# Reordering two attention stages of a two-layer diffusion trunk on one core

**Profile.** How to read it: one execution, slowest core, us unless ns; L and a number is a source line. 1 busy time by engine, 2 the same in 40 slices (tenths; PEclk the granted TensorE clock), 3 DMA queues, 4 the chain that set the end, 5 groups by cost and what they waited for, 6 DMA issues and landing times.

```text
span 1771.1 us, 21584 instructions
## 1 busy us (share of the span) xinstructions
PE 1673.0 (94%) x8858; PEld 1151.4 (65%) x8859; DVE 786.2 (44%) x949; ACT 667.2 (38%) x736; POOL 262.4 (15%) x98
## 2 busy tenths in 40 slices
PE   5999897999999989996999999999999999999998
PEld 3566486778887868665665655666655666666664
DVE  3147635122223257346545454464544645434443
ACT  4222525112222255444445343353434533343432
POOL 0100001001011002001222122221212301111210
PEclk9999999999999999998999999999999999999999
DMA  9783731552222224024799999999999999899992
GB/s 385 292 305 120 278 126 56 182 190 95 96 95 105 73 84 144 24 75 140 294 409 409 406 401 409 409 409 404 403 409 409 409 392 375 296 350 349 362 364 95
DMA packets 158056, 470.66 MB, mean 266 GB/s; under 512 B 8473, under 2 KB 34178, under 8 KB 151298
## 3 DMA queue, kind: packets, MB, share of 16 engines
q1 hardware_dynamic: 154754, 463.28, 69.1%
q10 hardware_dynamic: 3200, 5.96, 1.0%
HBM read 468.13 MB, written 1.07 MB: 265 GB/s over the span
## 4 chain that ended last, share of the span: by engine, by line
PE 78%; DMA 5%; ACT 5%; POOL 4%; DVE 4%; issue 2%; SPq 0%; DVEq 0%; ACTq 0%
PE PS L329 15%; PE PS L331 14%; PE PS L330 14%; PE PS L2368 7%; PE PS L2383 4%; POOL low L310 4%; ACT high L301 3%; PE PS L2564 3%; PE PS L2303 3%; PE PS L2305 2%; PE PS L2304 2%; DMA raw<-in_moe_w_in_dram 2%; PE PS L1943 2%; PE PS L2553 2%; DVE low L310 1%
## 5 line engine op out<-in xcount | busy, mean ns | idle before, releaser
L310 DVE TENSOR_TENSOR low<-raw,high 128x2048 fp32r<-128x2048 f32 (+3 forms) x171 | 352.1, 2064 | 298.7 <-ACT high L301 298.3
L301 ACT ACTIVATE high<-raw 128x2048 fp32r<-128x2048 f32 (+2 forms) x171 | 323.5, 1893 | 415.3 <-PE PS L331 263.7
L329 PE MATMUL PS<-high,ah 128*128 128x512 f32 (+2 forms) x918 | 367.6, 400 | 17.8 <-DVE al L491 5.5
L330 PE MATMUL PS<-low,ah 128*128 128x512 f32 (+2 forms) x918 | 356.7, 389 | 0.0
L331 PE MATMUL PS<-high,al 128*128 128x512 f32 (+2 forms) x918 | 356.5, 388 | 0.0
L310 POOL TENSOR_TENSOR low<-raw,high 128x1024 fp32r<-128x1024 f32 (+2 forms) x56 | 179.2, 3199 | 1074.0 <-ACT high L301 1060.1
L329 PEld LDWEIGHTS PS<-high,ah 128*128 128x128 f32 x918 | 173.8, 189 | 93.4 <-issue 39.4
L331 PEld LDWEIGHTS PS<-high,al 128*128 128x128 f32 x918 | 173.7, 189 | 35.9
L330 PEld LDWEIGHTS PS<-low,ah 128*128 128x128 f32 x918 | 174.2, 190 | 31.5
L329 PE MATMUL PS<-ah,high 128*128 128x512 f32 x368 | 144.5, 393 | 1.7 <-DVE low L310 1.7
L331 PE MATMUL PS<-ah,low 128*128 128x512 f32 x368 | 143.3, 389 | 0.0
(11 more groups left out here) (394 smaller groups left out, 1854.5 us busy)
## 6 DMA issues: line engine op xcount, KB each, us to landing
raw<-in_moe_w_in_dram SPq DMA_DIRECT2D x150, 1024.0 KB, 13.6
raw<-in_moe_w_out_dram SPq DMA_DIRECT2D x75, 1024.0 KB, 12.0
raw<-in_ada_w_dram SPq DMA_DIRECT2D x48, 1024.0 KB, 8.7
X<-in_moe_w_in_dram SPq DMA_DIRECT2D x28, 1024.0 KB, 13.9
ah_behind<-in_moe_w_in_dram SPq DMA_DIRECT2D x25, 1024.0 KB, 13.6
raw<-in_ffn_w_in_dram SPq DMA_DIRECT2D x22, 1024.0 KB, 5.3
al_behind<-in_moe_w_in_dram SPq DMA_DIRECT2D x21, 1024.0 KB, 14.4
al_behind<-in_moe_w_out_dram SPq DMA_DIRECT2D x16, 1024.0 KB, 12.9
```

Of the source, the lines that this page charges most:

```text
L301: act.activation(high[n % SPL][:, 0:width], buf[:, 0:width], ACT.Copy).then_inc(high_made, 1)
L310: eng.tensor_tensor(low[n % SPL][:, c0:c1], buf[:, c0:c1], high[n % SPL][:, c0:c1].bitcast(F32), ALU.subtract).then_inc(low_made[n % SPL], 1)
L329: pe.matmul(o, sh, mh, start=start, stop=False)
L330: pe.matmul(o, sh, ml, start=False, stop=False)
```

**Timings so far.**

| | before |
|---|---|
| time, median of 3 runs | 1771.96 us (1768.17 to 1775.12) |
| profiled execution, its time | 1772.95 us |
| its span in the trace | 1771.1 us |
| TensorE matmul busy | 1673.0 us, 94% of the span |
| VectorE, ScalarE, GpSimd busy | 786.2, 667.2, 262.4 us |
| TensorE idle for VectorE or ScalarE, 100 to 480 us, first attention lines | 3.8 us before transposes, 1.9 us before values, 1.6 us before the output blocks |
| TensorE busy, five stretches of 10 us from 170 to 220 us | 7.94, 8.88, 8.39, 8.59, 8.18 us |
| TensorE busy, six stretches of 10 us from 730 to 790 us | 9.31, then 10.00 in each |
| granted TensorE clock, 170 to 180 and 220 to 230 us | 0.83 of full speed |

**Computes.**

```python
def block_attention(q, k, v, scale):            # per block of 128 queries
    sc = jnp.einsum('bqhgd,bthd->bhgqt', q_blk, k) * scale
    p = jax.nn.softmax(sc, axis=-1)
    return jnp.einsum('bhgqt,bthd->bqhgd', p, v)

def chunk_spatial_gating(u, v, norm_g, ws, bs): # 4 groups of 128 columns, chunks of 128 tokens
    u = jax.nn.gelu(u)
    v = jax.nn.gelu(v)
    vc = rms_norm(v, norm_g)                    # per group, then in chunks
    mixed = jnp.einsum('gij,bnjgc->bnigc', ws, vc) + bs.T[:, :, None]
    return u * mixed

# layer 0, 256 latent and 256 context tokens, width 1024
u, v, q, k, val = jnp.split(h @ w_in, cuts, axis=-1)    # w_in: 1024 x 2048
# q, k: rms_norm per head of 128, then rotary; 4 query heads, 2 key heads
y = jnp.concatenate([chunk_spatial_gating(u, v, ...), block_attention(q, k, val)]) @ w_out
# then a dense SwiGLU

# layer 1, 256 latent queries, 512 keys, 8 heads
q = concat([q_nope (128), q_rope (64)]); k = concat([k_nope (128), k_rope (64, shared)])
y = block_attention(q, k, v, scale) @ w_o
# then top-2-of-8 SwiGLU experts
```

**Change tried.** Layer 0, before its first attention: the token mixing is issued inside the last projection chunk, into four banks instead of two; the copies of the q and k/value chunks out of PSUM go block by block (`part_done`) instead of after the whole chunk; the norm of k is made in two halves; transposes of q and of the gated u alternate two by two; the last conditioning product comes after the transposes of k.

First attention: the splits of three output-weight units are made at other steps and in halves; a head's values come before the step's transposes; the output products of block 0 over the first two units stand inside the tail of the attention, and the rest of the first two units goes by blocks and not by units.

Second attention: tiles go by pairs of heads. The four 128-row and 64-row score products of two tiles are issued as the two 128-row ones, then the two 64-row ones, one from partitions 0 to 63 and one from 64 to 127. The three output blocks that stood at steps 12, 14 and 16 stand behind the last scores. VectorE's order of work changes in the same way as the others' and is left out below.

```diff
+        def half_high(act, n, part):
+            u = slot(n)
+            cols = slice(part * (UNIT // 2), (part + 1) * (UNIT // 2))
+            act.wait_ge(raw_loaded[u % RAW], 16 * (u // RAW + 1))
+            act.wait_ge(unit_used, n - SPL + 1)
+            last = act.activation(high[n % SPL][:, cols], raw[u % RAW][:, cols], ACT.Copy)
+            if part:
+                last.then_inc(high_made, 1)
+
+        def half_low(dve, n, part):
+            if makers(n) == 2:
+                if part:
+                    vector_low(dve, n)
+                return
+            cols = slice(part * (UNIT // 2), (part + 1) * (UNIT // 2))
+            dve.wait_ge(high_made, n + 1)
+            last = dve.tensor_tensor(low[n % SPL][:, cols], raw[slot(n) % RAW][:, cols],
+                                     high[n % SPL][:, cols].bitcast(F32), ALU.subtract)
+            if part:
+                last.then_inc(low_made[n % SPL], 1)
...
-        HIGH_AT = [[5, 7, 15], [9, 11, 13]]
-        LOW_AT = [[6, 8, 17], [10, 12, 14]]
+        HIGH_AT = [2, 3, 6, 7, 10, 11]
+        LOW_AT = [4, 5, 8, 9, 12, 13]
+        SPLIT_AT = [1, 3, 5]
+
+        def att_place(a, i):
+
+            if a == 0:
+                return i // 2, i % 2
+            return i // 4 * 2 + i % 2, i // 2 % 2
...
+            def pair_scores(c):
+                for i in (2 * c, 2 * c + 1):
+                    h, b = att_place(a, i)
+                    if i >= 2:
+                        pe.wait_ge(m["exp"], i - 1)
+                    pe.matmul(PS[:, i % 2, :], qnT[:, h, b * P:(b + 1) * P], knT[:, h, :], start=True, stop=False)
+                for i in (2 * c, 2 * c + 1):
+                    h, b = att_place(a, i)
+                    r = slice(64 * (h % 2), 64 * (h % 2) + 64)
+                    pe.matmul(PS[:, i % 2, :], qrT[r, h // 2, b * P:(b + 1) * P], krT[r, :],
+                              start=False, stop=True).then_inc(m["scored"], 1)
...
+                pe.wait_ge(m["pt"], 2 * h + 2 if a == 0 else h // 2 * 4 + 3 + h % 2)
...
+            if a:
+                for c in range(PAIRS_OF_HEADS):
+                    if c >= 3:
+                        values(c - 3)
+                    pair_scores(c)
+                    if c:
+                        turn(2 * c - 2)
+                        turn(2 * c - 1)
+                values(5)
+                step(0)
+                turn(14)
+                turn(15)
+                step(1)
+                values(6)
+                values(7)
+                step(2)
+                return
+            for i in range(n):
+                scores(i)
+                step(i)
+                if i >= 4 and i % 2 == 0:
+                    values((i - 4) // 2)
+                if i == 2:
+                    pe.wait_ge(s["cat_low"], 4)
+                if i >= 2:
                     turn(i - 2)
-                if i >= 3 and (i - 3) % 2 == 1:
-                    values((i - 3) // 2)
+            turn(n - 2)
+            values(n // 2 - 2)
+            after(0)
+            turn(n - 1)
+            after(1)
+            values(n // 2 - 1)
...
+            if a:
+                for c in range(PAIRS_OF_HEADS):
+                    if c >= 3:
+                        upper(c - 3)
+                    exp(2 * c)
+                    if c:
+                        copy(2 * c - 2)
+                    exp(2 * c + 1)
+                    if c:
+                        copy(2 * c - 1)
+                    if c in SPLIT_AT:
+                        between(SPLIT_AT.index(c))
+                upper(5)
+                copy(14)
+                copy(15)
+                upper(6)
+                upper(7)
+                return
...
-                act.wait_ge(unit_used, end)
                 for b in range(NB):
+                    if ch < 2 or b == NB - 1:
+                        act.wait_ge(unit_used, end)
+                    else:
+                        act.wait_ge(s["part_done"], 3 * (ch - 2) + b + 1)
+                    if ch == 3 and b == NB - 1:
+                        act.wait_ge(s["gn_ms"], 3)
+                        act.activation(sc[:, 96:100], sc[:, 96:100], ACT.Sqrt).then_inc(s["gn_root"], 1)
...
+            def cat_move(g):
                 act.wait_ge(s["cat_turned"], g + 1)
                 act.activation(ahk[:, g, :], PS[:, 2 + g, :], ACT.Copy).then_inc(s["cat_high"], 1)
+
+            for j in (0, 2):
+                for h in (j, j + 1):
+                    qk_move(h)
+                for g in (j, j + 1):
+                    cat_move(g)
+            act.wait_ge(s["gn_ms"], 4)
+            act.activation(sc[:, 100:104], sc[:, 100:104], ACT.Sqrt).then_inc(s["gn_root"], 1)
+            gates_out(0, 4, 7)
             for h in range(4, 6):
                 qk_move(h)
-            att_act(act, 0, lambda j: split_high(act, N_ABOUT + j))
+            att_act(act, 0, lambda j: half_high(act, N_ABOUT + j // 2, j % 2))
...
-            mean_squares(qg, 16)
+            mean_squares(qg, 16, s["q_copied"])
...
+            def key_squares(j):
+                b2, c4 = slice(2 * j, 2 * j + 2), slice(96 + 4 * j, 100 + 4 * j)
+                dve.wait_ge(s["kv_copied"], 2 * j + 2)
+                link(dve.tensor_tensor(sq[:, b2], kv4[:, b2], kv4[:, b2], ALU.mult))
+                link(dve.tensor_reduce(kss[:, b2], sq[:, b2], AXX, ALU.add))
+                dve.tensor_scalar(sc[:, c4], sc[:, c4], 1.0 / P, EPS, ALU.mult, ALU.add).then_inc(s["gn_ms"], 1)
+
+            def key_roots(j):
+                dve.wait_ge(s["gn_root"], 3 + j)
+                link(dve.reciprocal(sc[:, 112 + 4 * j:116 + 4 * j], sc[:, 96 + 4 * j:100 + 4 * j]))
+
+            dve.wait_ge(s["qn_ready"], 1)
+            key_squares(0)
+            key_roots(0)
             for b in range(NB):
+                if b == LB:
+                    key_squares(1)
+                    cat_lower(0, 1)
+                    key_roots(1)
...
+                        elif kh and ch >= 2:
+                            last.then_inc(s["part_done"], 1)
+                        if ch == 3 and (kh, b) == (0, 1):
+                            mix_tokens()
...
+            pe.wait_ge(s["qn_ready"], 1)
+            pe.wait_ge(s["gated"], NB)
+            for h in range(2):
+                qk_turn(h)
+            for g in range(2):
+                cat_turn(g)
+            for h in range(2, 4):
+                qk_turn(h)
+            pe.wait_ge(s["kv_copied"], NB)
+            for g in range(2, 4):
+                cat_turn(g)
+            pe.wait_ge(s["gate_cols"], 1)
+            pe.transpose(PS[0:32, 7, 0:P], gcol[:, 0:32], ident).then_inc(s["gate_turned"], 1)
+            for a in range(24, 31):
                 ada(a, 6)
             pe.wait_ge(s["kn_ready"], 1)
-            pe.wait_ge(s["gate_rows"], 1)
             for h in range(4, 6):
                 qk_turn(h)
+            ada(31, 6)
+            pe.wait_ge(s["gate_rows"], 1)
             pe.wait_ge(s["qk_ready"], 6)
...
-            att_pe(pe, 0, conditioning)
-            pe.wait_ge(att[0]["low"], 8)
-            pe.wait_ge(s["cat_low"], 4)
...
+            def beginnings(b):
+                for j in range(2):
+                    last = about_block(j, b)
+                    if b == NB - 1:
+                        last.then_inc(unit_used, 1)
+
+            def first_rows(part):
+                if part == 0:
+                    for j in range(2):
+                        unit_ready(pe, N_ABOUT + j)
+                    pe.wait_ge(s["cat_low"], 4)
+                    pe.wait_ge(att[0]["exp"], 16)
+                about_block(part, 0)
+
+            att_pe(pe, 0, conditioning, first_rows)
+            pe.wait_ge(att[0]["pt"], 16)
+            beginnings(1)
+            pe.wait_ge(s["cols_taken"], 4)
+            ada_turn(4, 6)
+            pe.wait_ge(att[0]["low"], 8)
+            beginnings(2)
             pe.wait_ge(s["cols_taken"], 5)
-            for j in range(2):
-                about_block(j, NB - 1).then_inc(unit_used, 1)
+            beginnings(3)
...
+            def second_block(j):
+                pe.wait_ge(att[1]["low"], 2 * j + 2)
+                unit_ready(pe, N_MLA + 9 + j)
+                wo_block(j, 1)
```

More of the change, by code:

```diff
@@ L402, in trunk @@
                 gate_cols gate_turned gate_rows ws_turned ws_ready dve_step
-                gelu_made q_copied kv_copied gn_ms gn_root vn_ready mix_done gated cat_turned
+                gelu_made part_done q_copied kv_copied gn_ms gn_root vn_ready mix_done gated cat_turned
                 cat_high cat_low qk_turned qk_ready qn_ready kn_ready
@@ L619, in trunk, with att_pe @@
         qrT = XC[:, 1024:2048].rearrange("p (h t) -> p h t", h=4)
+        PAIRS_OF_HEADS = 8
         ATT = [dict(n=16, scale=HD ** -0.5), dict(n=16, scale=(HD + CROPE) ** -0.5)]
         MX, NBI, SUM, REC = 16, 32, 48, 64
-        HIGH_AT = [[5, 7, 15], [9, 11, 13]]
-        LOW_AT = [[6, 8, 17], [10, 12, 14]]
+        HIGH_AT = [2, 3, 6, 7, 10, 11]
```

(95 more changed lines are left out.)

**Estimate beforehand.** TensorE, 94% busy, was taken to set the end. First stage 4.5 + 6 - 4 = 6.5 us saved, with the second attention's 5 us together 11 us: 1761 us, range 1752 to 1769 us.

**Outcome.** Run time went up by 0.52%.

The changed kernel took 1780.94 us (median of 20 runs, 1774.0 to 1785.38) against 1771.59 us (20 runs): ratio 1.0052, 95% interval 1.0042 to 1.0061. It is slower by 9.3 us where 11 us were forecast the other way.

What follows compares the result with a forecast made beforehand.

Steps and rivals of the forecast that it cites:

- the wait for the third unit: First attention, tile 10: ScalarE stands some 6 us for the third output unit's load, of which 2 come back.
- the 6 us of the tail: First attention's tail, tile 11 to first output product: output blocks inside it and split halves save 6 us.
- the 5 us of the second attention: Second attention: 8 pairs save 8.4 us, less three waits of about 1.2 us for a copy: 5 us saved.
- Earlier first scores: Projection end to first attention's scores: mixing under the projection, conditioning-load waits merely moving; 4.5 us saved.
- 4 us of mixing: Between projection and first scores: about 4 us of mixing go under the projection, though VectorE still has to gate.
- a net 4 in the sum: First stage: cost of the third unit's wait, some 6 us less 2 given back, entered as minus 4.
- the 8.4 us of the eight pairs: Second attention: two 64-row score products on different row halves run side by side; 8 pairs save 8.4 us.
- The strongest way to the other side: 64-row products do not overlap, third unit's wait costs its full 8 us and more: 1776 us; no separate chance given.

**Why the prediction was wrong.**

The main cause of the slowdown: the first attention now splits the third output-weight unit at its tile 10, while the buffer for that unit's load is released only by a conditioning product of tile 11. ScalarE stood 7.5 us for the load and TensorE 7.3 us for ScalarE. With that split moved to tiles 14 and 15 and nothing else, the kernel took 1773.0 us instead of 1780.9. The second cause is the second attention: put back alone it gave 1777.0 us, and both together 1765.6 us, below the 1771.7 of the kernel before. So the steps that failed are the size of the wait for the third unit, the 6 us of the tail, and the 5 us of the second attention.

- Earlier first scores, forecast 4.5 us saved. The two profiled executions show 7.3 us from the projection's first product to the first scores (135.6 to 128.3); four more profiled kernels with the same code up to there took 128.8 to 133.2 us, so the mean of the five, 130.8, is 4.8 us less. The number held, and its reason did not. The forecast took 4 us of mixing off because it goes under the projection; but both are TensorE's work, the projection kept TensorE full, and the mixing still takes it 3.5 us, where it took 4.0 and 0.3 of waiting. Before (two lines) and changed (one):

```profile
153.38 1.95 PE L2008 MATMUL PS<-work,mixc 128*128 128x128 f32 x16
155.65 2.19 PE L2008 MATMUL PS<-work,mixc 128*128 128x128 f32 x16 [0.33 <-DVE work L1419]
135.27 3.73 PE L2071 MATMUL PS<-work,mixc 128*128 128x128 f32 x32
```

  Without the mixing, TensorE needs 17.1 us from there to the first scores before and 13.3 us changed. What went away are its short waits between the projection and the first scores, 3.4 us in five against 1.2 us in two (2.1 and 1.2 of them for conditioning loads), and slow work: before, the last conditioning product took 1.93 us and the transposes behind it 1.77, at a granted clock of 0.50 in the middle, where they take 1.06 and 1.09 now. Part of what remains of the 7.3 us lies earlier, near 85 us, where TensorE waited 2.5 us for ScalarE before and 1.6 us changed; in two other kernels with the changed code it waited 2.8 and 4.1 us there. That a wrong term gave the right sum is luck.

- "Output blocks inside it and split halves should save 6 us." This term was too large. With the third unit's wait taken away, the first attention is 44.4 us instead of 47.0: 2.6 us, of which the dense part behind it gives 0.5 back (509.8 to 510.2 us). The tail itself did lose waits: from the last scores to the first output product TensorE waited 3.3 us before (0.44, 1.27 and 1.59) and 0.9 us in that kernel. But values and transposes still have to be done, now between output products; and the body of the attention waits longer. Its waits for VectorE and ScalarE grew from 4.9 to 7.3 us: before, 3.8 of them stood in front of transposes, where now 6.0 stand in front of values. The change put a head's values ahead of the step's transposes, and the forecast has no term for that. From the first scores to the first output product TensorE waits 8.2 us before and 8.1 us in that kernel. No run put this order back alone, so that the order is the cause is argued from the places of the waits, not shown.

- The third unit, forecast as "some 6 us", of which 2 would come back. The mechanism was right: the split wanted at tile 10 a load that only the conditioning product of tile 11 released. That the load landed at 210.1 us, close to the 211 forecast for the old time, is in part luck: it was issued 3.3 us earlier than in the kernel before (202.92 against 206.24 us) and took 7.2 us where about 5 were reckoned. The size of the term was wrong. ScalarE stood 7.5 us where some 6 were forecast, and moving the split later made the first attention 8.8 to 11.0 us shorter (44.4 us against 53.2 to 55.4 in three kernels with the early split), against a net 4 in the sum. A wait of ScalarE was taken for a partly hidden one; but TensorE could do only one more tile's scores and a conditioning product before it stood as well, 7.3 us; and after the gap the granted clock was 0.50 until 215 us, where values that otherwise take 1.13 us took 2.07. Nothing was given back. The Trainium skill (Perfetto Trace Analysis, Tensor Engine Instruction) says that ScalarE and VectorE take their instructions strictly in order, and the trace agrees: the copy that TensorE wanted stood behind the split that had no data yet.

- The second attention, forecast "5 us saved". Two of its parts were right: products of 64 rows on different halves of the rows do run side by side, 1.13 us for two where one took 1.12, so the 8.4 us of the eight pairs were there to be had; and the values of even heads wait 1.2 us three times for a copy behind an exponential: with only 128 columns of each of the three units split there, those waits and no more were left (3.7 us in three). What was left out is where the splits stand. Before, a unit's high part was made at one tile and its low part one tile later, with output products for TensorE at steps 12, 14 and 16. In pairs, high (1.9 us) and low (2.3 us) stand at the end of the same pair, VectorE waits for ScalarE, and the next pair's maximum waits for both; the output products are all behind the last scores and fill none of these waits. The three waits measured 3.5, 3.2 and 2.1 us, 5.0 us more in sum than with those narrow splits. A filling of the pipeline at the start was left out too: 1.8 and 0.8 us before the second and third pairs' scores, since both tiles of a pair have to be scored before the next exponential can free a bank. And TensorE's slower work after the gaps came on top: values of 1.9 us took 3.66 and 2.93 us, scores of 1.88 us took 2.28 and 2.68. These terms add up to 8.4 us saved, 11.3 waited (five waits) and 4.0 worked more slowly, 6.9 us lost; measured were 5.3 us lost where 5 were to be saved, and the difference of 1.6 us is not accounted for.

- The sum. Forecast 11 us faster; the two profiled executions, before and changed, show 7.3 - 8.4 = 1.1 us lost from the projection to the first output product, 0.1 in the dense part, 5.3 in the second attention, and 0.8 us given back in the experts; the rest of the 6.8 us is the 1.0 us by which the projection began later. The strongest way to the other side was named with the wait for the third unit "and more"; but it also supposed that the 64-row products would not overlap, which was not needed: they overlapped, and it was slower still.

**What to carry to other kernels.**

When a load is needed at step n, follow the queue back to the step that frees its buffer, and count the loads ahead of it: here the freeing step came one tile after the needing one, and the load, issued after four others of 1 MB, took 7.2 us to land. A split, copy or any other work for later is free only where the in-order engine that does it has slack and where none of its neighbours waits for what stands behind it. With both halves of a two-engine split (high, then low) at the end of one step, the next step stood behind both here; a step of other work between the halves, as in the kernel before, is the likely remedy, which no run tried alone. When TensorE's own work is made shorter in a pipeline that was full, look at once at what the other engines have to deliver per step: here the saved time turned into waiting, and the clock fell around several of the gaps. Work moved under a stage in which TensorE is full saves none of TensorE's own time; only the waits around it can go.

**What the runs showed of the hardware.**

A gap can cost more than its length. After 7.3 us of standing, values whose usual record group takes 1.13 us took 2.07; after a gap of 3.49 us, eight records of values took 3.66 us instead of 1.89; after one of 1.24 us they took 1.99. But the length of the last gap alone does not decide it. The same values after the same gap of 2.08 us, in the changed kernel (first line) and in the one with the third unit split late (second), and the second pair's scores after 1.8 us, in the same two kernels:

```profile
183.96 3.07 PE L701 MATMUL PS<-work 128*128 128x256 f32 x8 [2.08 <-ACT work L764]
186.07 1.99 PE L701 MATMUL PS<-work 128*128 128x256 f32 x8 [2.08 <-ACT work L764]
738.65 1.98 PE L675 MATMUL PS<-work 128*128 128x512 f32 x4 [1.78 <-ACT X L753]
730.07 3.27 PE L675 MATMUL PS<-work 128*128 128x512 f32 x4 [1.77 <-ACT X L753]
```

Where the work was slow the granted clock was 0.50 from 185 to 188 us and 0.66 on average from 730 to 735 us; beside the two quick lines it was 1.00. So a short gap costs clock in one execution and none in another, and why is open. The window of the changed kernel with the granted clock (PEclk) from 205 to 215 us, around the longest gap:

```profile
205.00:215.00 10.00, 3.02 (x8) 2.17 (x8) 0.52 (x2) 3.15 (x7) 0.00 (x0) 0.68 0.91 321
```

and the same stretch in the kernel with both causes put right:

```profile
205.00:215.00 10.00, 9.10 (x54) 5.04 (x47) 5.61 (x19) 5.82 (x16) 0.00 (x0) 1.00 1.06 378
```

The columns are: stretch, us, busy time and count of TensorE, its weight loads, VectorE, ScalarE and GpSimd, granted clock, share and GB/s of the transfers. In this stretch the clock was granted in full where TensorE had only short waits, and 0.68 on average where it had stood for 7.3 us. The kernel before, with no gap above 1.6 us there, also ran at 0.50 in two short stretches, 171 to 173 and 222 to 224 us.
